# Sample attention over pieces of four sequences, and a search over 112 instead of 256 pairs of key scores

**Profiler page.** One profiled execution on the slowest core, in us unless ns is written; L12 is line 12 of the kernel. 1 busy time (PEld: TensorE's weight loads), 2 busy tenths in 40 slices (PEclk: granted clock), 3 DMA queues, 4 the chain that ended last, 5 costly groups with the idle time before them and its releaser, 6 DMA issues. The chain is left out here.

```text
span 3538.3 us, 54538 instructions
## 1 busy us (share of the span) xinstructions
PE 3280.9 (93%) x20435; PEld 1982.6 (56%) x20435; DVE 2574.1 (73%) x5334; ACT 1314.2 (37%) x2581; POOL 1028.2 (29%) x1074
## 2 busy tenths in 40 slices
PE   7999888699899897999999999996999999999997
PEld 4668642376456554556565655653555555555554
DVE  4222651354433499999999999986889888898887
ACT  3000551222110123566666766762222222222222
POOL 0000000000000003699989999972111111111110
PEclk9999999778899999999999999998999999999998
DMA  3220975522422353778788887789878877878774
GB/s 144 95 95 31 313 249 224 184 95 101 180 63 82 111 182 122 240 259 287 264 287 284 284 283 266 278 293 403 305 289 301 293 283 296 301 288 294 297 285 153
DMA packets 213105, 803.41 MB, mean 227 GB/s; under 512 B 33825, under 2 KB 92321, under 8 KB 169089
## 3 DMA queue, kind: packets, MB, share of 16 engines
q1 hardware_dynamic: 176000, 531.81, 41.4%
q0 software_dynamic: 36864, 268.45, 21.6%
HBM read 665.19 MB, written 201.98 MB: 245 GB/s over the span
## 5 line engine op out<-in xcount | busy, mean ns | idle before, releaser
L1665 PE MATMUL psum<-arena 128*128 128x400 f16 x6144 | 1097.2, 337 | 48.7 <-DVE arena L1713 48.2
L2022 PE MATMUL psum<-arena 128*128 128x400 f16 x6144 | 1049.5, 332 | 26.6 <-DVE arena L2068 26.6
L2022 PEld LDWEIGHTS psum<-arena 128*128 128x128 f16 x6144 | 596.5, 97 | 479.6 <-DVE arena L2068 26.9
L1665 PEld LDWEIGHTS psum<-arena 128*128 128x128 f16 x6144 | 597.4, 99 | 476.7 <-DVE arena L1713 57.7
L1637 POOL TENSOR_SCALAR arena<-arena 128x128 f16<-128x128 f16 x800 | 713.0, 904 | 52.4 <-DVEq L1843 26.6
L116 POOL DMA_INDIRECT arena<-in_experts,arena x256 | 303.3, 1185 | 1176.1 <-DVE arena L149 1080.1
L135 ACT ACTIVATE arena<-arena 128x1 f32<-128x1 f32 x256 | 51.8, 202 | 919.5 <-DVE arena L128 919.4
L149 DVE SCALAR_TENSOR_TENSOR arena<-arena 128x1024 f32<-128x1024 f32 x256 | 331.0, 1293 | 18.2 <-issue 3.3
L2075 DVE TENSOR_TENSOR arena<-arena,psum 128x800 f32<-128x800 f32 x256 | 252.4, 986 | 107.7 <-PE psum L2022 107.7
L128 DVE CUSTOM_DVE_ANT_0 arena<-arena 128x1024 f32<-128x1024 f32 x256 | 312.0, 1221 | 16.2 <-DMA arena<-in_experts,arena 15.1
L1894 ACT ACTIVATE arena<-arena 128x128 f16<-128x128 f16 x800 | 245.8, 390 | 87.3 <-DVE arena L1851 87.2
(11 more groups left out here) (230 smaller groups left out, 3564.4 us busy)
## 6 DMA issues: line engine op xcount, KB each, us to landing
arena<-in_u_feat SPq DMA_DIRECT2D x128, 512.0 KB, 6.9
arena<-in_experts SPq DMA_DIRECT2D x128, 512.0 KB, 5.3
scratch_acts<-arena SPq DMA_DIRECT2D x128, 400.0 KB, 4.3
arena<-scratch_gates SPq DMA_DIRECT2D x32, 1600.0 KB, 7.9
arena<-scratch_acts SPq DMA_DIRECT2D x128, 400.0 KB, 6.7
scratch_gates<-arena SPq DMA_DIRECT2D x48, 1024.0 KB, 7.1
out_k_win_sample<-in_cache_k SPq DMA_DIRECT2D x32, 1022.0 KB, 21.8
out_v_win_sample<-in_cache_v SPq DMA_DIRECT2D x32, 1022.0 KB, 21.7
```

The lines of the kernel that those rows point to most:

```text
L1665: last = pe.matmul(psum[:, 2 * p + k, 0:SLD], w[:, s, q, :], xs[:, q, k * SLD:(k + 1) * SLD], start=q == 0 and w is u_hi and xs is x_hi, s ...
L2022: last = pe.matmul(psum[:, 2 * (n % BANKS) + i, 0:SLD], w[:, s, k, q * P:(q + 1) * P], hs[:, s, k, i * SLD:(i + 1) * SLD], start=k == 0 an ...
```

**Starting point.**

| what | value |
|---|---|
| time, median of 3 runs | 3542.86 us (3542.26 to 3546.55) |
| profiled execution, its own time | 3540.11 us |
| profiled execution, span | 3538.3 us |
| TensorE busy over the span | 93% |
| VectorE busy over the span | 73% |
| first load of keys issued, last load of values issued | 504.5 us, 625.3 us |
| TensorE waits for keys in the sample attention | 19.5 us, 4 times |
| TensorE waits for L1713 (VectorE) from 1300 to 2440 us | 35.7 us, 15 times |
| TensorE waits for picks (VectorE, L1813) in the same stretch | 18.6 us, 5 times |

**Task.**

```python
def attention_sample(q, k, v, cache_k, cache_v):      # 8 sequences x 4 queries x 8 heads of 64
    kk = jnp.concatenate([cache_k, k], axis=1)        # 2048 cached rows; 896 of them are ever read
    vv = jnp.concatenate([cache_v, v], axis=1)
    parts = [dilated_branch_sample(q, kk, vv, d, w // d, n_buf) for (w, d) in ATT_BRANCHES]
    return combine_branches(parts), ...               # one softmax over all branches

def peer(xn, wq, sub_keys, u, v):                     # 1056 tokens, 8 heads
    ...
    v1, i1 = lax.top_k(s1, 16)                        # 16 best of 128 keys, first half
    v2, i2 = lax.top_k(s2, 16)                        # and second half, sorted
    cand = (v1[..., :, None] + v2[..., None, :]).reshape(n, 8, 256)
    cidx = (i1[..., :, None] * 128 + i2[..., None, :]).reshape(n, 8, 256)
    sv, si = lax.top_k(cand, 16)                      # 16 best pairs
    e = jnp.take_along_axis(cidx, si, axis=-1)
    g = jax.nn.softmax(sv, axis=-1)
    ...                                               # sum over experts of g * gelu(x . u[e]) * v[e]
```

**Change tried.** In the sample attention the loads are cut across sequences: a piece of keys holds 128 features of four sequences, a piece of values 128 rows of four sequences. Keys have four buffers, which lie where the six buffers of the values lie later. The matmuls of a piece alternate between the four sequences, so that neighbours write different groups of 32 columns. In the expert inputs the pair search leaves out pairs that can't be among the 16 best of two sorted lists (places a and b, counted from 0, both at 4 or more): 4 full rows of 16 and 12 rows of 4, 112 sums; the place of a sum is turned into its two parts with a few more operations.

```diff
-        keys = [at(word, 4, NKEY), at(F0, 4, NKEY)]
-        vals = [at(word + 4 * NKEY, KT, 512), at(F0 + 4 * NKEY, KT, 512)]
+        CHUNK = ROUND * NKEY
+        homes = (word, F0)
+        keys = [at(homes[i // 2] + i % 2 * CHUNK, ROUND, NKEY) for i in range(4)]
+        vals = [at(homes[i // 3] + i % 3 * ROUND * 512, ROUND, 512) for i in range(6)]
...
+            def load_keys(n):
+                if n >= 4:
+                    sp.wait_ge(keys_used, n - 3)
+                sp.dma_start(keys[n % 4], x["keys_feat"][n]).then_inc(keys_loaded[n % 4], 16)
+            def load_vals(n):
+                if n < 6:
+                    sp.wait_ge(keys_used, 6 if n < 3 else 8)
+                else:
+                    sp.wait_ge(vals_used, n - 5)
+                sp.dma_start(vals[n % 6], x["vals_tok"][n]).then_inc(vals_loaded[n % 6], 16)
             load_keys(0)
+            load_keys(1)
             sp.wait_ge(new_ready, 9)
+            load_keys(2)
             ...
+            for n in range(3, 8):
+                load_keys(n)
+            for n in range(2 * KT):
+                load_vals(n)
...
+            def scores(r):
                 for q in range(4):
+                    pe.wait_ge(keys_loaded[q], 16 * (r + 1))
+                    for (k0, k1, bank) in ((0, 512, 2 * r), (512, NKEY, 2 * r + 1)):
+                        for b in range(ROUND):
+                            last = pe.matmul(psum[32 * b:32 * b + 32, bank, 0:k1 - k0],
+                                             q_apart[:, q, ROUND * r + b, :], keys[q][:, b, k0:k1],
+                                             start=q == 0, stop=q == 3)
+                    last.then_inc(keys_used, 1)
...
+            def values(r):
                 pe.wait_ge(turn_copied, 2 * r + 2)
                 for k in range(KT):
+                    n = KT * r + k
+                    pe.wait_ge(vals_loaded[n % 6], 16 * (n // 6 + 1))
+                    for b in range(ROUND):
+                        last = pe.matmul(psum[32 * b:32 * b + 32, 6 + r, :], turned[:, k, 32 * b:32 * b + 32],
+                                         vals[n % 6][:, b, :], start=k == 0, stop=False)
+                    last.then_inc(vals_used, 1)
...
+FULL_ROWS, SHORT = 4, 4
+PAIRS = FULL_ROWS * 16 + (16 - FULL_ROWS) * SHORT
...
-        sums = at(word, PH, 256); one_hot1 = at(word, P, 16); word += 2048
+        sums = at(word, PH, PAIRS); one_hot1 = at(word, P, 16); word += 2048
...
                 def add_pairs():
-                    dve.tensor_tensor(sums[r] (16 x 16), ALU.add)
+                    dve.tensor_tensor(sums[r, :, 0:full] (4 x 16), ALU.add)
+                    dve.tensor_tensor(sums[r, :, full:PAIRS] (12 x 4), ALU.add)
...
                 def places_to_parts():
+                    short_shift, offset = 2, 16 * FULL_ROWS - SHORT * FULL_ROWS
                     dve.tensor_scalar(parts_i[r, 0, :], best_i[r], 4, None, ALU.logical_shift_right)
-                    dve.tensor_scalar(parts_i[r, 1, :], best_i[r], 15, None, ALU.bitwise_and)
+                    dve.tensor_scalar(parts_i[r, 1, :], best_i[r], short_shift, None, ALU.logical_shift_right)
+                    dve.tensor_copy(place[r], best_i[r])
                     dve.drain()
                     dve.tensor_copy(parts[r], parts_i[r])
                     dve.drain()
+                    dve.scalar_tensor_tensor(out=parts[r, 0, :], in0=parts[r, 1, :], scalar=-float(offset // SHORT),
+                                             in1=parts[r, 0, :], op0=ALU.add, op1=ALU.max)
+                    dve.drain()
+                    dve.tensor_scalar(parts[r, 1, :], parts[r, 0, :], float(SHORT), float(offset), ALU.mult, ALU.add)
+                    dve.drain()
+                    dve.scalar_tensor_tensor(out=parts[r, 1, :], in0=parts[r, 0, :], scalar=16.0, in1=parts[r, 1, :],
+                                             op0=ALU.mult, op1=ALU.min)
+                    dve.drain()
+                    dve.tensor_tensor(parts[r, 1, :], place[r], parts[r, 1, :], ALU.subtract)
+                    dve.drain()
```

More of the change, by code:

```diff
@@ L966, in attend_sample @@
         word += 8
-        keys = [at(word, 4, NKEY), at(F0, 4, NKEY)]
-        vals = [at(word + 4 * NKEY, KT, 512), at(F0 + 4 * NKEY, KT, 512)]
-        assert word + 4 * NKEY + KT * 512 <= WORDS
+        CHUNK = ROUND * NKEY
+        homes = (word, F0)
+        keys = [at(homes[i // 2] + i % 2 * CHUNK, ROUND, NKEY) for i in range(4)]
+        vals = [at(homes[i // 3] + i % 3 * ROUND * 512, ROUND, 512) for i in range(6)]
+        assert word + 2 * CHUNK <= WORDS and 3 * ROUND * 512 <= 2 * CHUNK
         f, k, silus = feat[:, FHF, :, :], mix[:, 4:8, :], (feat[:, FHQ, :, :], feat[:, FHG, :, :])
-        word = F0 + 4 * NKEY + KT * 512
+        word = F0 + 2 * CHUNK
         resets = at(word, T); word += T
@@ L981, in attend_sample @@
         constants_loaded = sem("sample_constants_loaded")
-        keys_loaded = [sem(f"keys_loaded{i}") for i in range(2)]
-        vals_loaded = [sem(f"vals_loaded{i}") for i in range(2)]
+        keys_loaded = [sem(f"keys_loaded{i}") for i in range(4)]
+        vals_loaded = [sem(f"vals_loaded{i}") for i in range(6)]
         zeroed = sem("q_zeroed")
@@ L987, in attend_sample @@
         vals_used = sem("vals_used")
+        scored = sem("sample_scored")
+        out_ready = sem("sample_out_ready")
         max_ready = sem("sample_max_ready")
@@ L1032, in _ @@
         def _(pe):
[L1033 to L1040, removed]
-                for q in range(4):
-                    last = pe.matmul(psum[rows, bank + 1, NKEY - 512:NCOL - 512], q_apart[:, q, b, :], k_new[:, q, :],
-                                     start=q == 0, stop=q == 3)
-                last.then_inc(keys_used, 1)
+            def scores(r):
+                for q in range(4):
+                    pe.wait_ge(keys_loaded[q], 16 * (r + 1))
[5 more added lines that the diff above has]
+                    last.then_inc(keys_used, 1)
+                for q in range(4):
+                    for b in range(ROUND):
+                        last = pe.matmul(psum[32 * b:32 * b + 32, 2 * r + 1, NKEY - 512:NCOL - 512],
+                                         q_apart[:, q, ROUND * r + b, :], k_new[:, q, :], start=q == 0, stop=q == 3)
+                last.then_inc(scored, 1)
             def turn(r):
@@ L1054, in turn @@
                 last.then_inc(turn_ready, 1)
-            def values(b):
-                r, col = b // ROUND, 32 * (b % ROUND)
+            def values(r):
                 pe.wait_ge(turn_copied, 2 * r + 2)
-                pe.wait_ge(vals_loaded[b % 2], 16 * (b // 2 + 1))
-                out = psum[col:col + 32, 6 + r, :]
                 for k in range(KT):
-                    pe.matmul(out, turned[:, k, col:col + 32], vals[b % 2][:, k, :], start=k == 0, stop=False)
-                last = pe.matmul(out, turned[0:NS, KT, col:col + 32], m["v"][0:NS, TT, :], start=False, stop=True)
-                last.then_inc(vals_used, 1)
+                    n = KT * r + k
+                    pe.wait_ge(vals_loaded[n % 6], 16 * (n // 6 + 1))
+                    for b in range(ROUND):
+                        last = pe.matmul(psum[32 * b:32 * b + 32, 6 + r, :], turned[:, k, 32 * b:32 * b + 32],
+                                         vals[n % 6][:, b, :], start=k == 0, stop=False)
+                    last.then_inc(vals_used, 1)
+                for b in range(ROUND):
+                    last = pe.matmul(psum[32 * b:32 * b + 32, 6 + r, :], turned[0:NS, KT, 32 * b:32 * b + 32],
+                                     m["v"][0:NS, TT, :], start=False, stop=True)
+                last.then_inc(out_ready, 1)
             def turn_out(r):
@@ L1073, in _ @@
             pe.wait_ge(new_ready, 9)
-            for b in range(SB):
-                scores(b)
+            for r in range(2):
+                scores(r)
             for r in range(2):
                 turn(r)
-                for b in range(ROUND * r, ROUND * r + ROUND):
-                    values(b)
+                values(r)
                 turn_out(r)
@@ L1119, in add_bias @@
             def add_bias(r):
-                dve.wait_ge(keys_used, ROUND * r + ROUND)
+                dve.wait_ge(scored, r + 1)
                 scores = psum[:, 2 * r:2 * r + 2, :].rearrange("p a b -> p (a b)")
@@ L1134, in write_out @@
             def write_out(r):
-                dve.wait_ge(vals_used, ROUND * r + ROUND)
+                dve.wait_ge(out_ready, r + 1)
                 if r >= 1:
@@ L1165, in copy_turned @@
                 if r >= 1:
-                    act.wait_ge(vals_used, ROUND * r)
+                    act.wait_ge(out_ready, r)
                 act.copy(turned[:, 0:4, :], psum[:, 4, :].rearrange("p (a b) -> p a b", a=4)).then_inc(turn_copied, 1)
@@ L1458 @@
 TILES = [0, TT] + list(range(2, TT)) + [1]
+FULL_ROWS, SHORT = 4, 4
+PAIRS = FULL_ROWS * 16 + (16 - FULL_ROWS) * SHORT
```

(19 more changed lines are left out.)

**Predicted.** The prediction took TensorE taking turns with loads to bound the sample attention, and VectorE to be the tighter engine in the expert inputs. It summed 3542.9 - 52 - 33 = 3458 us, range 3430 to 3495.

**After the run.** The kernel now needs 2.5% less time.

The kernel took 3454.93 us (median of 4 runs, 3452.67 to 3456.45) against 3542.56 us before in the same job: ratio 0.975, 95% interval 0.9733 to 0.9767. It is 87.6 us faster; 3458 us had been forecast.

The account below looks back on a forecast made before the run.

Parts of the forecast that it names:

- the sample attention would last as long as its loads: Sample attention: matmuls side by side put TensorE below the loads; stage lasts some 88 us, 52 us saved.
- the allowance for gaps at the buffers: Sample attention: part of what lifts 70 us of loads to some 88 us, with first landing and last round's writing.
- the overlap from the paired heads: Paired heads alternate two column groups at 0.48 ns a column against 0.86; side by side should pay in sample attention too.
- two groups would already bring TensorE below the loads: Sample attention: with four column groups, or even only two, TensorE needs less time than the loads.
- VectorE's relief: Expert inputs: 5 us less VectorE work for each of nine tiles, 46 us in all.
- The search itself: Expert inputs: 150 ns less, 40 times a tile, gives 6 us; the pair sum gives 1 us.
- The longer way from place to parts: Expert inputs: turning a sum's place into its two parts takes back about 2 us a tile on VectorE.
- How much of the relief arrives: Expert inputs: of 46 us off VectorE, 33 us shorten the kernel; nearly all comes through in the first three tiles.
- the 4 to 5 us of holes in TensorE: Expert inputs, after the first three tiles: the gain comes through only up to each tile's TensorE idle time.
- The way in which the kernel was to become slower: Sample attention: four groups don't overlap, values start some 20 us later, added operations eat search's gain: 3560 us; slower 0.04.
- the sum of 85 us: Whole kernel: 52 us from the sample attention and 33 us from the expert inputs, taken off 3542.9 us.

**Why the prediction came out right, and where its terms were off.**

The main cause is that matmuls which write different groups of 32 columns run at the same time. Score and value matmuls fell from 53.0 and 49.5 us of busy time to 19.9 and 18.1 us, the sample attention became as long as its loads, and that stage gave 57 of the 87.6 us. With the four sequences put into one group of columns, all loads and buffers left as they are, busy times of 50.5 and 48.4 us came back and HGRN2 started 43.7 us later than with the whole change. The second cause is time taken from VectorE in the expert inputs: the search over 112 sums alone made that stage 31.5 us shorter and the kernel 3512.9 us long against 3547.8 us.

- That the sample attention would last as long as its loads was right. From 510 to 570 us the DMA engines moved 418 to 433 GB/s without a break, and TensorE waited for all 8 pieces of keys and before 9 of the 14 of values. The Trainium skill, page "DMA: Bandwidth & Descriptors", section "Where 436 GB/s comes from", has 435 GB/s as the ceiling of the fabric and some 358 GB/s as one core's half of an HBM stack, and says that the second binds for loads from HBM. Here, with one core in use, it did not: the loads ran at 418 to 433 GB/s, just under the first.
- The size of this term was a little off: 88 us forecast from the first load to the end of the stage, 81 us measured (505.2 to 586.1 us), so 57 us gained in place of 52. The prediction had allowed some 18 us on top of 70 us of loads, for the first landing, gaps at the buffers and the last round, and 11 us were needed: TensorE started on the last piece of values, as soon as it had landed, at 581.1 us, 76 us after the first load was issued, and the last round took 5 us more. The step that failed is the allowance for gaps at the buffers: with four buffers of keys and six of values no window of 10 us from 510 to 570 us shows one.
- The prediction read the overlap from the paired heads, which alternate two groups, and carried it on to four without a row that showed four. It held: at the full clock, 16 records of the value matmuls took 1.92 us, 120 ns each, against 442 ns in the kernel before (49.5 us for 112), where neighbours write the same group: 3.7 times. The Trainium skill, page "TensorEngine Tiling (Array Packing)", section "Theoretical Speedup", gives up to 4 times where one dimension is at most 32; the trace agrees with 3.7. That two groups would already bring TensorE below the loads was right too: with the four sequences sent to two groups in turn, scores and values took 29.2 and 27.1 us of busy time, the loads moved 410 to 429 GB/s from 510 to 580 us, and HGRN2 started 4.7 us later than with four.
- VectorE's relief was mis-sized: 46 us forecast (nine times the 5 us a tile are 45), 39.8 us measured (1169.95 to 1130.15 us busy in the stage). The search itself gave what it should, 7 us a tile or 63 us: maxima, places, replacements and pair sums fell from 154.9 to 91.3 us. The longer way from place to parts, put at about 2 us a tile or 18 us, cost 12.0 us in five added kinds of operation. That leaves 51.6 us; the other 12 us or so went to operations that the change does not touch and that became slower, a term that the prediction had put at nothing. The largest are the 800 one-hot rows, 217.3 to 224.0 us.
- How much of the relief arrives was about right: 33 us forecast, 30 us measured. The prediction counted it in waits alone. Of the 30 us, TensorE's idle time gave 21 us, and 9 us came from its busy time, which fell from 1157.8 to 1148.8 us for the same matmuls; the granted clock in the stage's first 250 us was 0.97 in place of 0.94. In the stage's first 250 us, where three tiles' searches follow each other and VectorE holds TensorE up, TensorE got 1285 of its matmuls done in place of 1203, some 16 us ahead at the 0.2 us that one takes on the stage's mean; the six later tiles brought the other 14 us, or 2.3 us each, less than the 4 to 5 us of holes in TensorE that the prediction had named as their bound.
- The way in which the kernel was to become slower, 3560 us if the groups did not overlap, had a wrong price. With all four sequences in one group the kernel took 3501.7 us. Values were indeed first requested 24 us later than before (552.4 against 528.3 us), but TensorE, busy with scores, never waited for them, and it saved 9.5 us of waits for keys. Nor did the added operations eat the search's gain: 12.0 us against the 63.6 us that it took out.

The stages gave 5 us more and 3 us less than forecast, so the sum of 85 us lies near the measured 87.6 us partly because the errors cancel. Within VectorE's relief they cancel too: 6 us too much for the added operations against 12 us of slowing that were not counted.

**What to carry to other kernels.**

Where several small problems (32 output rows here) lie behind one another on TensorE, cut the loads across the problems, so that neighbouring matmuls can go to different groups of columns. Look first whether the kernel has a place that does this already: its ns per column is the measure. Stop when TensorE waits for the loads at every piece: the step from two groups to four was worth little here, since two had already put TensorE below the DMA. Take operations out of the engine that holds TensorE up, count what the longer decoding costs, and bound the gain by TensorE's holes in that stretch, not by the time removed; look at the granted clock in that stretch too, as 9 of the 30 us came from TensorE's busy time.

**What the runs showed of the hardware.**

TensorE's granted clock moved between 1.00 (2.4 GHz) and 0.50 (1.2 GHz) while it waited for loads. Some windows of 1 us of the kernel after (busy us and count of PE, clock of PE, DMA share, GB/s):

```profile
554.00:555.00 1.00, 0.76 (x8) 1.00 1.03 418
555.00:556.00 1.00, 0.00 (x0) 0.90 1.01 410
556.00:557.00 1.00, 0.54 (x4) 0.50 1.06 442
...
562.00:563.00 1.00, 0.99 (x8) 0.68 1.00 418
563.00:564.00 1.00, 0.24 (x4) 1.00 1.00 418
```

It began to fall between 555 and 556 us, while TensorE ran nothing, and rose again after 562 us, with TensorE busy for more than half of each us just before. Eight records of the value matmuls took 1.94 us at the lower level and 1.06 us at the higher. With all four sequences in one group, when TensorE was busy for 8.8 to 10 of each 10 us, the clock stayed at 1.00 from 520 to 590 us. The lower clock did not make the pieces of values late: 1.94 us still fit into the 2.3 to 2.5 us from one piece to the next.

GpSimd's own 800 one-hot rows took longer on the mean with the short search. Three rows of groups (busy us, mean ns | idle before), first the kernel before:

```profile
L1637 POOL TENSOR_SCALAR arena<-arena 128x128 f16<-128x128 f16 x800 | 713.0, 904 | 52.4 <-DVEq L1843 26.6
```

then the attention with the old search, and the search over 112 sums with the old attention:

```profile
L1646 POOL TENSOR_SCALAR arena<-arena 128x128 f16<-128x128 f16 x800 | 711.8, 903 | 60.7 <-PE psum L1701 31.0
```

```profile
L1643 POOL TENSOR_SCALAR arena<-arena 128x128 f16<-128x128 f16 x800 | 747.1, 947 | 43.5 <-DVEq L1867 25.6
```

The code of these rows is the same in all three. The rise goes with the search, on both engines: the mean on GpSimd by 5%, the 800 rows on VectorE by 1 to 3% (217.3 us before, 220.2 us with the search alone, 224.0 us with the whole change). The mean misleads here, since the usual row on GpSimd did not change, as the shortest, middle and longest duration show (ns; the kernel before, then the search alone):

```profile
L1637 POOL TENSOR_SCALAR arena<-arena x800: 592/603/3992, 1366.2 to 2356.6; 128x128 f16<-128x128 f16 x160
```

```profile
L1643 POOL TENSOR_SCALAR arena<-arena x800: 590/606/3916, 1359.3 to 2332.1; 128x128 f16<-128x128 f16 x160
```

By the start and end of each instruction in the traces, rows that overlap one of VectorE's dot products of 1024 elements (L128) took 2.3 us on the mean in both, and there are 106 of them in place of 87; rows that overlap neither a dot product nor another operation on two tensors took 0.61 us in both. So more rows came to stand beside the dot products. The Trainium skill, page "GPSIMD Engine Reference", section "Specifications", says that GpSimd shares its SBUF interfaces with VectorE and that there is contention with VectorE's instructions that have two SBUF inputs; the long rows beside the dot products agree with that. It is not shown as the cause, since a long row is also likelier to meet one, and no run here took either engine's part away.
